# Sample-state reads, K=32 updates and decay matmuls issued in pieces inside the projection tiles of a hybrid recurrent decoder trunk

## The chip, the core and the metric

The kernel runs on one core of one Trainium2 chip. The metric is the device time in microseconds of one launch. The core has a tensor engine (TensorE, PE in the rows; PEld is its weight load), a vector engine (VectorE, DVE), a scalar engine (ScalarE, ACT), and a queue that issues the weight transfers (SyncE, SP). Each runs its own list of instructions in order and waits on semaphores that the others raise. TensorE's clock has two levels, 1.2 and 2.4 GHz; the profile gives the granted one as a share of 2.4 GHz.

## What is computed

One inference step of a two-layer decoder trunk with model width 1024, for a prompt of 512 tokens and, beside it, 8 sampled sequences of 4 tokens with recurrent states of their own. The weights are shared, so the kernel works on 512 + 32 = 544 token columns. A layer, cut to what matters here:

```python
x = x + 0.5 * swiglu(rmsnorm(x), w_ffn1_in, w_ffn1_out)
xn = rmsnorm(x)
q, k, v, gates, ... = split(xn @ w_in)
# mLSTM, 4 heads, per chunk; C is the state (DV x DK), the sample group starts from its own C0
num = (q k^T * exp(D - m)) v + s_inter * (C q)
h   = num / max(|den|, exp(-m));   C = decay * C + (v * wk)^T k
# GLA, 4 heads, per chunk; log_a = log_sigmoid(glr @ w_gla_lr2 + b) / 16 is the decay per key dimension
o = A v + (q * exp(b)) S;          S = exp(b_L) * S + (k * exp(b_L - b))^T v
# RG-LRU, 8 blocks, behind a causal convolution
merged = sum_b sigmoid(gate_b) * branch_b
x = x + merged @ w_out
x = x + 0.5 * swiglu(rmsnorm(x), w_ffn2_in, w_ffn2_out)
```

For the 8 sampled sequences every head reads the old state (`C q`, `S q`: a 128x128 matrix against 4 columns, for each sequence and each half of the 256 value dimensions) and updates it (an outer product over the 32 sample tokens).

## The kernel before

Activations lie transposed, features on the partitions, tokens in the columns. A projection is made block by block: a weight block of 1024 x 256 is loaded (SyncE), split by ScalarE (`wh`, L703) and VectorE (`wl`, L968) into two halves, and multiplied in three passes. `tile` (L358) makes one output tile of 128 features by 544 tokens: 8 k steps of 3 passes of 2 column halves, 48 records of 272 columns. `pair_block` issues the two tiles of a block; `after_first` is a callback between them. `value_tiles` (L432) makes the value projection with the tokens on the partitions. Two accumulators, `stream_a` and `stream_b`, alternate; VectorE's `take` empties them. Other matmuls, plain f32, which show as two records each, write to `Q` (`mix`), four banks of 512 columns.

The order of the work is written out by hand, per engine, and is the same in each of the 4 heads of a branch.

An mLSTM head on TensorE has four blocks. First block: queries and keys; second: values. Then come the scores with small matmuls (L489 to L499). Third block (output gates): a tile, `updates` (L506, the products of the four chunks for the chunk states), a tile. Then the waits for the chunk states (`a_c`) and for the sample states (`a_cs`), `over_chunks(2)` (L515 and L517, the denominators, 128 columns each), and for both value halves the product of the sample scores (L524, 32 columns) and the reads of the sample states (L457: 8 matmuls of 4 columns, 16 records), then the small ones of the denominator (L524, L528, L529) and the outputs of the chunks (`over_chunks(0)`, `over_chunks(1)`). Fourth block (branch gates): a tile, `mean` (column sum L472 and two `sample_updates`, L465, each two K=32 matmuls of 256 columns), a tile. Then a second column sum, and the last two pairs of updates, each after a wait for VectorE to have emptied the bank (`head_samples`).

A GLA head begins with the two decay matmuls (L555, K=16), which wait for the root of the head before (`root_done`, ScalarE's L787), since they write to the banks from which it reads. Then come queries and keys, values, a tile, the scores over eight levels in a ring of four banks (L577 to L589, emptied by VectorE's L1308 and L1311), a tile, the chunk updates (L595), a tile, the wait for the chunk states (`b_c`) and the sample states (`b_cs`), two sample reads (L601 and L457), the outputs (L608 and L610), one pair of updates, the last tile, and the other three pairs around a column sum.

VectorE makes the chunk states in `states` (L1135 for the first chunk, L1137 for the next three) after `take_gate` and, in GLA, after a `split_lo` of the next weight block. `sample_states` (L1147) applies the updates to the sample states.

Of the kernel before, what the change touches and what calls it, by code (L numbers as in the profile page):

```python
# [27 lines left out]
P = 128  # L28
# [3 lines left out]
T = 512  # L32
# [13 lines left out]
NL = len(LEVELS)  # L46
NLS = 2
# [40 lines left out]
class Chain:  # L88
# [31 lines left out]
def trunk(nc, x_T, w_up1, w_down1, w_mix, w_gates, w_o, w_up2, w_down2, vec, b_if, w_lr2, w_ra, w_ri, consts, level_masks,  # L120
          m0, c0, n0, s0, h0, conv0, o_y, o_pc, o_pm, o_ps, o_ph, o_pconv,
          o_sc, o_sn, o_sm, o_ss, o_sh, o_sconv, rows_dram):
    with ExitStack() as ctx:
# [229 lines left out]
        def _(pe):  # L353
# [121 lines left out]
            def mlstm_head(L, i):  # L475
# [32 lines left out]
                pair_block(n + 2, t + 4, 0, updates)  # L508
# [11 lines left out]
                pe.wait_ge(a_c, B * NC + NC)  # L520
                over_chunks(2)
                pe.wait_ge(a_cs, B * 32 + 32)
                for v in range(3):
                    pe.matmul(Q[:, 3, v * NS:(v + 1) * NS], val[0:NS, NC, v * P:(v + 1) * P], wS[0:NS, sm],  # L524
                              start=True, stop=False, skip_group_check=True)
                    if v < 2:
                        sample_states(3, v, v * NS, lambda s_, v_: CS[:, s_, v_ * P:(v_ + 1) * P])
                pe.matmul(Q[:, 3, 2 * NS:3 * NS], ones[:], qn[:], start=False, stop=True, skip_group_check=True)  # L528
                pe.matmul(Q[:, 3, 3 * NS:3 * NS + SEQS], Kts[:], Ex[0:NS, T + TS - 1:N:TS],  # L529
# [16 lines left out]

            def gla_head(L, i):
# [4 lines left out]
                pe.wait_ge(b_lr, B * 16 + 16)  # L552
                pe.wait_ge(root_done, L * (2 * HEADS) + HEADS + 1 + i)
                for h in range(2):
                    mm = pe.matmul(Q[:, h, 0:HALF], lr2[64:80, :], xg[64:80, h * HALF:(h + 1) * HALF],  # L555
                                   start=True, stop=True)
                mm.then_inc(b_z, 1)
                pair_block(n, t, 0)
# [37 lines left out]

                def outputs():
                    pe.wait_ge(b_c, B * NC + NC)
                    pe.wait_ge(b_cs, B * 16 + 16)
                    for v in range(2):  # L600
                        pe.matmul(Q[:, 2, v * NS:(v + 1) * NS], val[0:NS, NC, v * P:(v + 1) * P], wS[0:NS, sm],  # L601
                                  start=True, stop=False, skip_group_check=True)
                        sample_states(2, v, v * NS, lambda s_, v_: CS[:, s_, v_ * P:(v_ + 1) * P])
# [993 lines left out]
```

## Time and profile before

| what | value |
|---|---|
| median of 3 runs | 3452.79 us (3448.68 to 3452.84) |
| the profiled execution | 3447.87 us |
| its span, first to last instruction | 3446.1 us |
| TensorE busy | 3320.0 us, 96% |
| VectorE busy | 1891.7 us, 55% |
| ScalarE busy | 1014.6 us, 29% |
| mean granted clock of TensorE | 0.96 |

The span holds, for each of two layers, a feed-forward part, the gates, four mLSTM heads, four GLA heads, the LRU pairs, the output projection and a second feed-forward part. The heads of the first layer lie at about 460 to 1093 us, those of the second at about 2174 to 2790. In rows, a duration is that of the records as the profile models them; as matmuls overlap in the pipeline, the distance between two starts tells better what a piece of work takes.

### The profile page before, as it was taken

The page shows a single profiled execution, that of the slowest core. Times are in us where ns is not written, and L with a number is a line of the kernel's source. Part 1 is how long each engine was busy: PE and PEld are TensorE (multiplying, and loading weights), DVE is VectorE, ACT ScalarE, POOL GpSimd, SP SyncE. Part 2 cuts the span into 40 slices and gives each one's busy share as a digit, 9 for nine tenths or more (in the row PEclk, how much of TensorE's full clock was granted, in tenths as well). Part 3 has the DMA queues.
Part 4 walks back from the last instruction along what each step waited for, and adds up shares of the span by engine and source line. Part 5 has one row for each costly group of instructions (what it writes and reads, how often), then busy time and mean ns, then how long its engine had stood idle before and what let it go on. Part 6 is the DMA issues. An engine that isn't in the chain of part 4 may idle for free.

```text
span 3446.1 us, 59571 instructions
## 1 busy us (share of the span) xinstructions
PE 3320.0 (96%) x25040; PEld 3245.3 (94%) x25040; DVE 1891.7 (55%) x2523; ACT 1014.6 (29%) x962; POOL 0.4 (0%) x9
## 2 busy tenths in 40 slices
PE   7999999999999889999999999999999998899997
PEld 7999989989999889999999999899899998899997
DVE  5434455556767775434444345555666677654344
ACT  4212322222332553212232123222332245432122
POOL 0000000000000000000000000000000000000000
PEclk9999989999999999999999999999999999999999
DMA  3222222232222122222222222222222222222222
GB/s 128 84 101 81 90 77 88 93 110 85 75 76 81 68 73 84 83 91 85 79 93 82 95 84 87 89 108 104 75 77 85 75 72 78 74 87 74 97 76 72
DMA packets 52053, 294.27 MB, mean 85 GB/s; under 512 B 9080, under 2 KB 12280, under 8 KB 23032
## 3 DMA queue, kind: packets, MB, share of 16 engines
q1 hardware_dynamic: 37296, 242.48, 20.6%
q10 hardware_dynamic: 14672, 50.60, 4.0%
q8 instruction: 60, 0.98, 0.1%
q14 instruction: 25, 0.20, 0.0%
HBM read 271.55 MB, written 21.50 MB: 85 GB/s over the span
## 4 chain that ended last, share of the span: by engine, by line
PE 80%; DVE 9%; ACT 6%; issue 4%; DMA 1%; DVEq 0%; ACTq 0%
PE stream_b L358 32%; PE stream_a L358 32%; PE stream_a L432 5%; PE mix L457 2%; ACT wh L703 2%; PE stream_b L432 1%; PE mix L465 1%; PE mix L515 1%; PE mix L608 1%; DVE wl L968 1%; PE mix L517 1%; PE mix L506 1%; DVE wS L1311 1%; DMA out_o_ss<-CS 1%; DVE rstd L993 1%
## 5 line engine op out<-in xcount | busy, mean ns | idle before, releaser
L703 ACT ACTIVATE wh<-stage 128x2048 fp32r<-128x2048 f32 (+2 forms) x246 | 436.2, 1774 | 814.8 <-PE stream_b L358 590.3
L968 DVE TENSOR_TENSOR wl<-stage,wh 128x2048 fp32r<-128x2048 f32 (+2 forms) x248 | 525.9, 2121 | 170.7 <-ACT wh L703 152.8
L358 PE MATMUL stream_a<-xh,wh 128*128 128x272 f32 x2560 | 553.1, 298 | 62.8 <-DVE lxs L1358 32.0
L358 PE MATMUL stream_a<-xl,wh 128*128 128x272 f32 x2560 | 542.0, 294 | 0.0
L358 PE MATMUL stream_a<-xh,wl 128*128 128x272 f32 x2560 | 542.0, 294 | 0.0
L358 PE MATMUL stream_b<-xh,wh 128*128 128x272 f32 x2560 | 536.7, 291 | 2.3 <-DVE xg L1073 2.3
L358 PE MATMUL stream_b<-xl,wh 128*128 128x272 f32 x2560 | 529.7, 288 | 0.0
L358 PE MATMUL stream_b<-xh,wl 128*128 128x272 f32 x2560 | 527.7, 288 | 0.0
L358 PEld LDWEIGHTS stream_a<-xh,wh 128*128 128x128 f32 x2560 | 417.1, 195 | 74.9 <-DVE lxs L1358 33.7
L358 PEld LDWEIGHTS stream_a<-xh,wl 128*128 128x128 f32 x2560 | 416.5, 195 | 0.0
L358 PEld LDWEIGHTS stream_b<-xh,wh 128*128 128x128 f32 x2560 | 403.4, 188 | 11.4 <-issue 5.3
L358 PEld LDWEIGHTS stream_a<-xl,wh 128*128 128x128 f32 x2560 | 413.5, 195 | 0.0
L358 PEld LDWEIGHTS stream_b<-xh,wl 128*128 128x128 f32 x2560 | 402.3, 189 | 0.0
L358 PEld LDWEIGHTS stream_b<-xl,wh 128*128 128x128 f32 x2560 | 399.6, 189 | 0.0
L959 DVE TENSOR_TENSOR us<-stream_b,rstd 128x544 f32<-128x544 f32 x88 | 63.8, 725 | 446.3 <-PE stream_b L358 446.1
L752 ACT ACTIVATE sg<-gs 128x544 f32<-128x544 f32 x88 | 58.3, 662 | 405.7 <-DVE gs L959 405.7
L432 PE MATMUL stream_a<-wh,xh 128*128 128x256 f32 x512 | 145.9, 285 | 6.1 <-DVE qT L959 6.1
L432 PE MATMUL stream_a<-wh,xl 128*128 128x256 f32 x512 | 146.6, 286 | 0.0
L358 PE MATMUL stream_a<-hl,wh 128*128 128x272 f32 x704 | 145.7, 288 | 0.0
L358 PE MATMUL stream_b<-hl,wh 128*128 128x272 f32 x704 | 145.7, 288 | 0.0
L432 PE MATMUL stream_a<-wl,xh 128*128 128x256 f32 x512 | 145.5, 284 | 0.0
L358 PE MATMUL stream_a<-hh,wh 128*128 128x272 f32 x704 | 145.5, 288 | 0.0
(304 smaller groups left out, 4767.4 us busy)
## 6 DMA issues: line engine op xcount, KB each, us to landing
stage<-in_w_up SPq DMA_DIRECT2D x88, 1024.0 KB, 4.8
stage<-in_w_mix SPq DMA_DIRECT2D x88, 1024.0 KB, 4.8
stage<-in_w_down SPq DMA_DIRECT2D x32, 768.0 KB, 4.2
stage<-in_w_down SPq DMA_DIRECT2D x32, 640.0 KB, 3.9
seven<-rows_scratch ACTq DMA_DIRECT2D x8, 1088.0 KB, 8.0
CS<-in_c ACTq DMA_DIRECT2D x8, 1024.0 KB, 4.6
out_o_sc<-CS ACTq DMA_DIRECT2D x8, 1024.0 KB
CS<-in_s ACTq DMA_DIRECT2D x8, 1024.0 KB, 4.8
```

What stands on the lines that cost most here:

```text
L358: mm = [pe.matmul(out(h), a(h), b(h), start=f, stop=z) for h in range(2)]
L432: mm = pe.matmul(out, a[:, k, tok:tok + C], b[:, j, k * DV:(k + 1) * DV], start=f, stop=z)
L457: mm = pe.matmul(Q[:, b_, out_col + s_ * TS:out_col + (s_ + 1) * TS], lhs_of(s_, v), qs[:, T + s_ * TS:T + (s_ + 1) * TS], start=False, st ...
L465: mm = pe.matmul(Q[:, b_, e * DV:(e + 1) * DV], Kws[:, 2 * pair_ + e, :], val[0:NS, NC, 0:DV], start=True, stop=True)
L506: pe.matmul(Q[:, c, 0:DV + P], Kw[:, c, :], val[:, c, :], start=True, stop=True).then_inc(a_u, 1)
L515: mm = pe.matmul(Q[:, v, sl], val[:, c, vs], wS[:, sl], start=True, stop=c == 0)
L517: mm = pe.matmul(Q[:, v, sl], Cst[:, c - 1, vs], qs[:, sl], start=False, stop=True)
L608: mm = pe.matmul(Q[:, v, sl], val[:, c, vs], wS[:, sl], start=True, stop=c == 0)
L703: act.activation(wh[:, slot, 0:width], stage[:, slot, 0:width], ACT.Copy).then_inc(hi_done, 1)
L752: act.activation(sg[:], gs[:], ACT.Silu).then_inc(silu_done, 1)
L959: ins = tt_(halves(dst), banks(pair[slot]), rs2, ALU.mult)
L968: tt_(wl[:, slot, 0:width], stage[:, slot, 0:width], wh[:, slot, 0:width].bitcast(F32), ALU.subtract).then_inc(split_done, 1)
```

## The change

It moves matmuls on TensorE; none is added and none is taken away. `pair_block` gets lists of (k, callback) pairs for its two tiles: the tile is issued up to k step k, then the callback's matmuls, then the tile goes on.

- mLSTM: the first sample read goes into the second tile of the third block, after 6 k steps, with both waits (sample states, chunk states). The second read and the denominators of the samples follow after `over_chunks(2)`. Of the four pairs of updates, the first stays in `mean`; the second and third are issued inside the next tile after 2 and 6 k steps; the fourth stays behind the column sum.
- GLA: the decay matmuls are issued after 3 k steps of the head's first tile, with their waits. The sample reads go into the first tile of the fourth block, after 3 and 6 k steps, the first with the waits for sample states and chunk states. The second and third pair of updates go into the last tile after 4 and 7 k steps, the fourth stays behind the column sum.
- The results of the sample reads lie in the last 128 columns of bank 3 (`SM`) instead of at the start of bank 3 or 2. In GLA VectorE applies the second pair after the sum of squares and the third between the steps of the last gate; the banks of the pairs alternate anew.

```diff
+SM = DV + P
...
-            def pair_block(n, t, j, after_first=None):
+            def pair_block(n, t, j, after_first=None, inside=((), ())):
                 block_ready(n)
-                tile(t, 0, KT, 2 * P, 0, weights=(wh[:, j], wl[:, j]))
-                if after_first:
-                    after_first()
-                tile(t + 1, 1, KT, 2 * P, P, weights=(wh[:, j], wl[:, j]))
+                for e in range(2):
+                    done = 0
+                    for k, between in inside[e]:
+                        tile(t + e, e, KT, 2 * P, e * P, weights=(wh[:, j], wl[:, j]), ks=range(done, k))
+                        between()
+                        done = k
+                    tile(t + e, e, KT, 2 * P, e * P, weights=(wh[:, j], wl[:, j]), ks=range(done, KT))
+                    if after_first and e == 0:
+                        after_first()
...
-                pair_block(n + 2, t + 4, 0, updates)
+                def sample_out(v):
+                    if v == 0:
+                        pe.wait_ge(a_cs, B * 32 + 32)
+                        pe.wait_ge(a_c, B * NC + NC)
+                    pe.matmul(Q[:, 3, SM + v * NS:SM + (v + 1) * NS], val[0:NS, NC, v * P:(v + 1) * P],
+                              wS[0:NS, sm], start=True, stop=False, skip_group_check=True)
+                    if v < 2:
+                        sample_states(3, v, SM + v * NS, lambda s_, v_: CS[:, s_, v_ * P:(v_ + 1) * P])
+
+                pair_block(n + 2, t + 4, 0, updates,
+                           ((), ((KT - 2, lambda: sample_out(0)),)))
...
-                pe.wait_ge(a_c, B * NC + NC)
                 over_chunks(2)
-                pe.wait_ge(a_cs, B * 32 + 32)
-                for v in range(3):
...
+                sample_out(1)
+                sample_out(2)
...
                     sample_updates(0, 2, a_us)
-                    sample_updates(1, 3, a_us)
-
-                pair_block(n + 3, t + 6, 1, mean)
+
+                def third():
+                    pe.wait_ge(head_samples, taken + 1)
+                    sample_updates(2, 2, a_us)
+
+                pair_block(n + 3, t + 6, 1, mean, ((), ((2, lambda: sample_updates(1, 3, a_us)), (6, third))))
                 pe.wait_ge(a_sqs, B + 1)
                 column_sum(hsq[:, 0], 0, a_var)
-                for e in (2, 3):
-                    pe.wait_ge(head_samples, taken + (e - 1))
-                    sample_updates(e, e, a_us)
+                pe.wait_ge(head_samples, taken + 2)
+                sample_updates(3, 3, a_us)
...
-                pe.wait_ge(b_lr, B * 16 + 16)
-                pe.wait_ge(root_done, L * (2 * HEADS) + HEADS + 1 + i)
...
-                pair_block(n, t, 0)
+                def decays():
+                    pe.wait_ge(b_lr, B * 16 + 16)
+                    pe.wait_ge(root_done, L * (2 * HEADS) + HEADS + 1 + i)
...
+                pair_block(n, t, 0, inside=(((3, decays),), ()))
...
+                def sample_out(v):
+                    if v == 0:
+                        pe.wait_ge(b_cs, B * 16 + 16)
+                        pe.wait_ge(b_c, B * NC + NC)
...
                 def outputs():
-                    pe.wait_ge(b_c, B * NC + NC)
-                    pe.wait_ge(b_cs, B * 16 + 16)
-                    for v in range(2):
...
-                    sample_updates(0, 3, b_us)
-
-                pair_block(n + 3, t + 6, 1, outputs)
+                    sample_updates(0, 2, b_us)
+
                 taken = L * (8 * HEADS) + i * 4 + (4 * HEADS + 1)
+                def second():
+                    pe.wait_ge(b_h, B + 1)
+                    sample_updates(1, 3, b_us)
+                def third():
+                    pe.wait_ge(head_samples, taken + 1)
+                    sample_updates(2, 2, b_us)
+
+                pair_block(n + 3, t + 6, 1, outputs,
+                           (((3, lambda: sample_out(0)), (6, lambda: sample_out(1))), ((4, second), (7, third))))
                 pe.wait_ge(b_sqs, B + 1)
-                sample_updates(1, 2, b_us)
-                pe.wait_ge(head_samples, taken + 1)
-                sample_updates(2, 3, b_us)
                 column_sum(hsq[:, 0], 0, b_var)
                 pe.wait_ge(head_samples, taken + 2)
-                sample_updates(3, 2, b_us)
+                sample_updates(3, 3, b_us)
...
-                sample_states(eb, 0, 3, b_us, B, number)
+                sample_states(eb, 0, 2, b_us, B, number)
                 square_sum(b_sq, B, b_sqs)
+                sample_states(eb, 1, 3, b_us, B, number)
                 take_gate(L, i, t + 7, 1, 1, acts + 3, "branch", gcol + 1,
-                          between=lambda: (sample_states(eb, 1, 2, b_us, B, number),
-                                           sample_states(eb, 2, 3, b_us, B, number)))
+                          between=lambda: sample_states(eb, 2, 2, b_us, B, number))
                 split_lo(n + 5, 1, 2 * D)
-                sample_states(eb, 3, 2, b_us, B, number)
+                sample_states(eb, 3, 3, b_us, B, number)
```

## Rows read from the trace of the kernel before

**Rows 1.** The page: busy us per engine; then the chain that ended last.

```profile
PE 3320.0 (96%) x25040; PEld 3245.3 (94%) x25040; DVE 1891.7 (55%) x2523; ACT 1014.6 (29%) x962; POOL 0.4 (0%) x9
...
PE 80%; DVE 9%; ACT 6%; issue 4%; DMA 1%; DVEq 0%; ACTq 0%
```

**Rows 2.** Timeline, TensorE, mLSTM head: start us, us, line, out<-in, shape, count.

```profile
572.83 0.39 PE L517 MATMUL mix<-qs,Cst 128*128 128x128 f32 x2
...
573.48 1.95 PE L457 MATMUL mix<-qs,CS 128*128 128x4 f32 x16
...
575.69 3.58 PE L457 MATMUL mix<-qs,CS 128*128 128x4 f32 x16
...
583.57 0.63 PE L517 MATMUL mix<-qs,Cst 128*128 128x128 f32 x2
```

**Rows 3.** Windows, mLSTM reads: stretch, us, PE busy (records), clock, DMA share, GB/s.

```profile
571.49:586.42 14.93, 14.93 (x86) 0.66 0.22 79
...
sum 117.58, PE 117.58; mean PE 14.70
```

**Rows 4.** Windows, GLA: from the chunk updates to the end of the outputs.

```profile
978.22:997.08 18.86, 18.79 (x122) 0.82 0.17 63
...
2597.61:2614.86 17.25, 17.19 (x123) 0.90 0.19 68
...
sum 148.87, PE 148.49; mean PE 18.56
```

**Rows 5.** Windows, GLA: L555 and the tile behind it.

```profile
764.11:774.16 10.05, 10.05 (x52) 0.69 0.58 212
...
2549.45:2556.67 7.22, 7.22 (x52) 1.00 0.73 193
...
sum 76.56, PE 76.55; mean PE 9.57
```

**Rows 6.** Waits of TensorE: who waited for whom, us in total, times, longest.

```profile
PE mix L555 <- ACT hsq L787: 12.6, 8, 2.5
PE mix L506 <- DVE Kws L1209: 9.9, 8, 1.7
```

**Rows 7.** Timelines, VectorE and TensorE, mLSTM: last chunk states, second tile's start.

```profile
565.10 2.09 DVE L1137 SCALAR_TENSOR_TENSOR Cst<-Cst,seven,mix 128x384 f32<-128x384 f32 x3
...
565.18 0.71 PE L358 MATMUL stream_b<-xh,wh 128*128 128x272 f32 x2
```

**Rows 8.** Timelines, ScalarE and TensorE, end of a GLA head.

```profile
926.18 0.71 ACT L787 ACTIVATE hsq<-mix,eps_t 128x544 f32<-128x544 f32 x1
...
921.54 1.99 PE L465 MATMUL mix<-val,Kws 32*128 32x256 f32 x8
```

**Rows 9.** Timelines, VectorE and TensorE, GLA: split, chunk states, first sample read.

```profile
981.68 2.29 DVE L968 TENSOR_TENSOR wl<-stage,wh 128x2048 fp32r<-128x2048 f32 x1 [1.08 <-ACT wh L703]
...
984.44 1.70 DVE L1137 SCALAR_TENSOR_TENSOR Cst<-Cst,sd,mix 128x256 f32<-128x256 f32 x3
...
986.19 0.40 PE L601 MATMUL mix<-wS,val 32*128 32x32 f32 x2
```

**Rows 10.** Timelines, all engines, GLA: from the decay bias to the first level.

```profile
930.90 0.79 DVE L1259 TENSOR_SCALAR seven<-mix,vectors 128x544 f32<-128x544 f32 x1 [0.78 <-DVE Hh L1342]
...
936.20 0.75 ACT L697 ACTIVATE seven<-seven,one_t 128x544 f32<-128x544 f32 x1
...
938.24 0.72 DVE L1263 SCALAR_TENSOR_TENSOR seven<-seven 128x544 f32<-128x544 f32 x1
...
954.92 1.23 DVE L1108 TENSOR_TENSOR val<-stream_a,rstdT 128x1024 f32<-128x1024 f32 x1 [1.61 <-PE stream_a L432]
...
960.97 0.07 DVE L1295 MEMSET t<- 128x8 f32 x1
...
966.08 0.69 DVE L1308 TENSOR_TENSOR wS<-mix,ident 128x512 f32<-128x512 f32 x1
...
963.57 1.05 PE L577 MATMUL mix<-qT,kT 128*128 128x128 f32 x8
```

More of the change, by code:

```diff
@@ L518, in over_chunks @@
                     return mm
-                pe.wait_ge(a_c, B * NC + NC)
                 over_chunks(2)
-                pe.wait_ge(a_cs, B * 32 + 32)
-                for v in range(3):
[L524 to L529, printed above, removed]
+                sample_out(1)
+                sample_out(2)
+                pe.matmul(Q[:, 3, SM + 2 * NS:SM + 3 * NS], ones[:], qn[:], start=False, stop=True,
+                          skip_group_check=True)
+                pe.matmul(Q[:, 3, SM + 3 * NS:SM + 3 * NS + SEQS], Kts[:], Ex[0:NS, T + TS - 1:N:TS],
                           start=True, stop=True).then_inc(a_den, 1)
@@ L550, in gla_head @@
                 t = L * LAYER_TILES + i * HEAD_TILES + (TILE_MIX + GATE_TILES + HEADS * HEAD_TILES)
-                pe.wait_ge(b_lr, B * 16 + 16)
-                pe.wait_ge(root_done, L * (2 * HEADS) + HEADS + 1 + i)
[L554 to L557, printed above, removed]
-                pair_block(n, t, 0)
+                def decays():
+                    pe.wait_ge(b_lr, B * 16 + 16)
+                    pe.wait_ge(root_done, L * (2 * HEADS) + HEADS + 1 + i)
+                    for h in range(2):
+                        mm = pe.matmul(Q[:, h, 0:HALF], lr2[64:80, :], xg[64:80, h * HALF:(h + 1) * HALF],
+                                       start=True, stop=True)
+                    mm.then_inc(b_z, 1)
+                pair_block(n, t, 0, inside=(((3, decays),), ()))
                 block_ready(n + 1)
@@ L595, in gla_head @@
                     pe.matmul(Q[:, c, 0:DV], Kw[:, c, :], val[:, c, 0:DV], start=True, stop=True).then_inc(b_u, 1)
-                def outputs():
-                    pe.wait_ge(b_c, B * NC + NC)
-                    pe.wait_ge(b_cs, B * 16 + 16)
-                    for v in range(2):
-                        pe.matmul(Q[:, 2, v * NS:(v + 1) * NS], val[0:NS, NC, v * P:(v + 1) * P], wS[0:NS, sm],
-                                  start=True, stop=False, skip_group_check=True)
-                        sample_states(2, v, v * NS, lambda s_, v_: CS[:, s_, v_ * P:(v_ + 1) * P])
+                def sample_out(v):
+                    if v == 0:
+                        pe.wait_ge(b_cs, B * 16 + 16)
+                        pe.wait_ge(b_c, B * NC + NC)
+                    pe.matmul(Q[:, 3, SM + v * NS:SM + (v + 1) * NS], val[0:NS, NC, v * P:(v + 1) * P],
+                              wS[0:NS, sm], start=True, stop=False, skip_group_check=True)
+                    sample_states(3, v, SM + v * NS, lambda s_, v_: CS[:, s_, v_ * P:(v_ + 1) * P])
+                def outputs():
                     for v in range(2):
@@ L1223, in mlstm_head @@
                 dve.wait_ge(a_den, B + 1)
-                for sl, den in ((slice(0, T), Q[:, 2, :]), (slice(T, N), Q[:, 3, 2 * NS:3 * NS])):
+                for sl, den in ((slice(0, T), Q[:, 2, :]), (slice(T, N), Q[:, 3, SM + 2 * NS:SM + 3 * NS])):
                     link(stt(tg[:, sl], den, -1.0, EM[:, sl], ALU.mult, ALU.max))
@@ L1228, in mlstm_head @@
                 link(tt_(nS[:, 1, :], nS[:, 0, :], SI[:, T + TS - 1:N:TS], ALU.mult))
-                link(tt_(Hh[:, :, T:N], Q[:, 3, 0:2 * NS].rearrange("p (v t) -> p v t", v=2),
+                link(tt_(Hh[:, :, T:N], Q[:, 3, SM:SM + 2 * NS].rearrange("p (v t) -> p v t", v=2),
                          spread(tg[:, T:N].unsqueeze(1), 1, 2), ALU.mult))
-                link(tt_(nS[:, 1, :], nS[:, 1, :], Q[:, 3, 3 * NS:3 * NS + SEQS], ALU.add))
+                link(tt_(nS[:, 1, :], nS[:, 1, :], Q[:, 3, SM + 3 * NS:SM + 3 * NS + SEQS], ALU.add))
                 dve.wait_ge(a_out, B + 1)
@@ L1333, in gla_head @@
                 dve.tensor_copy(Hh[:, :, 0:T], Q[:, 0:2, :])
-                dve.tensor_copy(Hh[:, :, T:N], Q[:, 2, 0:2 * NS].rearrange("p (v t) -> p v t", v=2)).then_inc(b_h, 1)
-                sample_states(eb, 0, 3, b_us, B, number)
+                dve.tensor_copy(Hh[:, :, T:N], Q[:, 3, SM:SM + 2 * NS].rearrange("p (v t) -> p v t", v=2)).then_inc(b_h, 1)
+                sample_states(eb, 0, 2, b_us, B, number)
                 square_sum(b_sq, B, b_sqs)
+                sample_states(eb, 1, 3, b_us, B, number)
                 take_gate(L, i, t + 7, 1, 1, acts + 3, "branch", gcol + 1,
-                          between=lambda: (sample_states(eb, 1, 2, b_us, B, number),
-                                           sample_states(eb, 2, 3, b_us, B, number)))
+                          between=lambda: sample_states(eb, 2, 2, b_us, B, number))
                 split_lo(n + 5, 1, 2 * D)
-                sample_states(eb, 3, 2, b_us, B, number)
+                sample_states(eb, 3, 3, b_us, B, number)
                 link(tt_(Hh[:], Hh[:], Gm[:], ALU.mult))
```

## The prediction

> **What bounds the kernel now.** I read the busy shares and the chain of waits first: TensorE is busy 96% of the span and carries 80% of the chain [rows 1]. So time is won only where TensorE stands idle, or where it runs the same instructions more slowly. Second, the timeline of TensorE inside an mLSTM head: sixteen sample-state reads (a 128x128 state against 4 columns) take 1.95 us, the next sixteen, just the same work, 3.58 us, and two pairs of 128-column records take 0.39 and 0.63 us [rows 2]. Third, windows cut by stage, which give the granted clock beside the busy time. The stage of those reads shows a mean clock of 0.66 with TensorE busy all the time [rows 3]: the clock fell from 2.4 to 1.2 GHz inside a run of few-column matmuls, without idleness, and came back while 128-column ones ran. I take the same view of the GLA heads, for the stage from the chunk updates to the outputs [rows 4] and for the start of a head [rows 5]. Fourth, TensorE's waits: 12.6 us in all before the decay matmuls of L555, which wait for the square root of the head before, and 9.9 us before L506 [rows 6].
>
> **The change, part by part** (16 heads: 8 mLSTM, 8 GLA; prices per head, then times 8).
>
> *mLSTM, the sample reads.* The stretch from the first L515 to the next tile takes 117.58 us in the eight heads, 14.70 each [rows 3]. At the full clock it would take about 10.1: 42 records of 128 columns at 0.112 (4.7), two reads of 2.2 each (573.48 to 575.69, by the starts, the small product between them included [rows 2]) and 1.0 for three small ones. The fall costs 4.6. The change puts the first read inside the projection tile before, after 6 of its 8 k steps, so that 12 dense records and 14 of 128 columns stand between the two reads. The wait that it brings along is free: the last of the four chunk states ends at 565.10 + 2.09 = 567.2, and TensorE comes to k step 6 at 565.18 + 36 x 0.13 = 569.9 [rows 7]. What stays together is the second read, the third value product, L528 and L529: 3.1 us of few columns, where 4.4 and then another 1.0 stood. No row has a run of 3.1 us, so its price lies between nothing and today's 4.6. GLA heads show what the shortest fall costs: 17.25 us at a mean clock of 0.90, 18.86 at 0.82 [rows 4], a step of 1.6. I take 2.0, a little over one such step, because 3.1 is nearer to 4.4 than to nothing. Three more changes between tile and small matmuls cost 0.1 each (a tile of 48 records ends 7.22 - 1.11 = 6.1 us after small matmuls [rows 5], and 48 x 0.125 = 6.0 inside a row of tiles). Gain 4.6 - 2.0 - 0.3 = 2.3, in all **-18**. Moving two of the four K=32 updates into the next tile costs nothing more: they wait for banks that VectorE has emptied some microseconds earlier.
>
> *GLA, the start of a head.* L555 and the tile behind it take 76.56 us in eight heads; the one head without a fall takes 7.22 [rows 5]. Three k steps now stand between the K=32 updates and the decay matmuls, and two of the three pairs of updates that stood here are inside the tile before. I expect no fall here; that one head had none with a gap of 1.3 us. 76.56 - 8 x 7.22 = 19 is the most that this gives, nothing the least, and I take all of it. The wait hardly shrinks. ScalarE ends the root 5.35 us after the last tile (926.18 + 0.71, the tile ending at 921.54 [rows 8]); up to there TensorE now has 1.1 (sum) + 1.06 (one pair) + 2.35 (18 records) = 4.5 us of work instead of 4.1. So 0.9 us stay of 1.25, and about 1.2 of 2.5 in the first head of each layer: 12.6 becomes 7.8, -5. With 0.1 for the switch: **-23**.
>
> *GLA, the wait that moves.* This is the part that speaks against the change. The first read now stands after 3 k steps of the tile behind the chunk updates, and it takes with it the wait for all four chunk states. VectorE makes these states only after the gate, and after a 2.29 us split that waits for ScalarE: the split starts at 981.68 and the states end at 984.44 + 1.70 = 986.14 [rows 9]. In the kernel before, TensorE comes to this wait at the end of the whole tile and starts on the read at 986.19 [rows 9], just in time. In the changed kernel it comes there thirty records of the tile earlier, at 986.19 - 30 x 0.13 = 982.25. Nothing in VectorE's order is changed ahead of the states. So TensorE stands for 3.9 us, with thirty tile records, both reads and the outputs queued behind it, and VectorE's take of the outputs behind those: 8 x 3.9 = **+31**.
>
> *GLA, the clock around that wait.* Today this stretch takes 148.87 us in eight heads [rows 4]; at the full clock 17.25 - 1.6 = 15.65 each, so the falls cost 23.7. Afterwards an idle gap of 3.9 us runs straight into a read of 2.2 us. The longest gap before L555, 2.5 us [rows 6], stands ahead of one of the slow stretches, 10.05 us at 0.69 [rows 5]. I count on a fall in every head. Its price lies between one step (1.6) and an mLSTM head's 4.6. I take 4.5, because read, three dense k steps and second read follow each other too closely for the clock to settle: 36 - 23.7 = +12, and two switches, +1.6: **+14**.
>
> *GLA, VectorE's chain to the scores.* Without the low clock at the head's start TensorE reaches its scores earlier than VectorE is used to. Counted from the end of the last tile, VectorE adds the decay bias at 930.90 - 921.54 = 9.4, perhaps 0.7 earlier since two pairs of sample updates are off its way; the logarithm is done 6.05 later; from there to the end of the products it is 961.04 - 938.24 = 22.8, less 1.6 of waiting for the value tile; then 5.1 to the first level [rows 10]. That is 41 to 41.8. TensorE gets to its scores at 36.6: 4.5, 0.9 idle and 1.1 for the decays, 30 records (3.8) and the 26.3 of the next tile, the values and the tile behind them (963.57 - 938.24, and 1.0 in which VectorE took the first tile). Today 966.08 - 963.57 = 2.5 lie between the two [rows 10]; then 4.4 to 5.2, which the ring of four banks passes on. If every wait inside the chain shrinks along (0.7 for ScalarE's table load, 0.4 for the gate's tile), it is 3.3. I take 0.9 more than today, nearer to that end, since these waits are TensorE's lateness, too: **+7**; the K=32 updates in the last tile add two switches, **+1.6**.
>
> Sum: -18 - 23 + 31 + 14 + 7 + 1.6 = **+12.6 us**. The profiled execution took 3447.87 us (span 3446.1), the median of the runs is 3452.79, 5 us more; the profile would give 3460, and for the median I forecast **3465 us**.
>
> A rule of the Trainium skill bears on this. What the rows show is a fall during 4.4 us of back-to-back four-column matmuls, TensorE never idle [rows 2, 3]. The page "TensorE: Matmul & The Clock Gate", section "Why this matters for your kernels", advises against idle gaps between bursts of matmuls and names idleness as what costs the clock in mid-kernel. By it the new gap in GLA is the thing to avoid, and the trace agrees; but spreading the mLSTM reads would bring nothing, and there the trace differs and the measured rows decide.
>
> **The rivals.**
> *The clock comes back quickly (faster).* If the fall after the new gap costs one step of 1.6 us instead of 4.5, the sum loses 8 x 2.9 = 23 and becomes -11: **3442 us**. For it: three of the eight GLA heads get away with one step (one of them stands in [rows 4]). Against it: they had no gap. It is decided by whether the three k steps behind the first read already run at 2.4 GHz.
> *The wait isn't there.* If the chunk states were done when TensorE reaches the third k step, the GLA stage would take 15.85 instead of 24.25 us: 8 x 8.4 = 67 less, **3398 us**. Only another order on VectorE or ScalarE than in [rows 9] could bring it, and that is not touched.
> *VectorE becomes the bound of the GLA heads.* My chain to the scores comes from a head in which TensorE was late; at its upper end, or with 1.5 us more per head, it is 12 us more: **3477 us**. It starts to cost when the first level is read more than 2.5 us after the scores begin.
> *Spreading does not help mLSTM.* If 3.1 us of few columns still cost today's 4.6 us, the -18 becomes +2: **3485 us**. The idleness rule would give that, too.
>
> **How the numbers follow.** Forecast 0.54, quick clock 0.16, no wait 0.06, VectorE 0.14, no gain in mLSTM 0.10. A measurement of this kernel tells about 0.2% (7 us) from no change, so the bounds are 3446 and 3460. The forecast with its own range of 3452 to 3476 gives 0.38 to slower, 0.15 to same, 0.01 to faster; quick clock 0.10 faster, 0.06 same; no wait 0.06 faster; the last two 0.24 slower. Together: faster 0.17, same 0.21, slower 0.62. The range takes in both ends of the clock's price in GLA and of the mLSTM price: 3442 to 3484; it leaves out the case without the wait and the tails.
>
> **What would show it.** In the changed kernel's waits of TensorE a new row for the first GLA read, released by VectorE's chunk states, with about 31 us in eight times. In the windows: a mean clock of the mLSTM stage above 0.66, and the GLA stage from the updates to the outputs near 24 us instead of 18.6. L555 and its tile near 7.3 us in nearly all heads, with 0.9 us of idle time before L555. I am wrong if the row for the chunk states is missing, if the clock is back within the first dense piece after the gap, or if mLSTM heads keep the full clock, or lose it as before.

## The result, and the profile after

| | kernel before | changed kernel |
|---|---|---|
| median of 4 runs, us | 3450.73 (3447.02 to 3452.84) | 3469.35 (3468.54 to 3474.69) |
| profiled execution, us | 3447.87 | 3469.87 |
| its span, us | 3446.1 | 3468.1 |
| mean granted clock | 0.960 | 0.966 |

The change makes the kernel slower: ratio 1.0058, 95% interval 1.0046 to 1.0070. One execution of the kernel of experiment 3 was slow (6367.94 us) and is left out of that kernel's time and ratio. The clock is up and the time is up, too: what was won in clock is less than what TensorE now waits. The page of the changed kernel says it in three lines that answer to [rows 1]: TensorE's busy time fell by 3.6 us, the span grew by 22.0, and VectorE has a larger part of the chain.

```profile
span 3468.1 us, 59563 instructions
...
PE 3316.4 (96%) x25040; PEld 3230.1 (93%) x25040; DVE 1890.1 (54%) x2523; ACT 1013.5 (29%) x962; POOL 0.4 (0%) x9
...
PE 77%; DVE 11%; ACT 6%; issue 4%; DMA 1%; DVEq 0%; ACTq 0%
```

TensorE's waits in the changed kernel (who waited for whom, us in total, times, longest), beside [rows 6]. The first is the LRU behind the GLA heads, 32.0 us before; the second is new; L572 are the decay matmuls, L555 before:

```profile
PE stream_a L359 <- DVE lxs L1386: 34.4, 8, 6.3
PE mix L620 <- DVE Cst L1165: 30.2, 8, 3.8
...
PE mix L572 <- ACT hsq L815: 7.5, 8, 1.0
```

One such wait in TensorE's timeline and, below, VectorE's at the same time (start, us, instruction; in brackets the idle time before it). After 18 records of the tile TensorE stands for 3.82 us; VectorE meanwhile makes the split and then the chunk states, in the order of [rows 9]. The read behind the gap takes 3.43 us and the next pairs of dense records start 0.45 to 0.60 us apart, where those before the gap started 0.25 apart: the clock is down.

```profile
890.08 0.41 PE L359 MATMUL stream_a<-xh,wl 128*128 128x272 f32 x2
890.34 0.41 PE L359 MATMUL stream_a<-xl,wh 128*128 128x272 f32 x2
894.57 0.40 PE L620 MATMUL mix<-wS,val 32*128 32x32 f32 x2 [3.82 <-DVE Cst L1165]
894.90 3.43 PE L463 MATMUL mix<-qs,CS 128*128 128x4 f32 x16
898.19 0.80 PE L359 MATMUL stream_a<-xh,wh 128*128 128x272 f32 x2
898.79 0.66 PE L359 MATMUL stream_a<-xh,wl 128*128 128x272 f32 x2
899.25 0.65 PE L359 MATMUL stream_a<-xl,wh 128*128 128x272 f32 x2
```

```profile
890.06 2.29 DVE L996 TENSOR_TENSOR wl<-stage,wh 128x2048 fp32r<-128x2048 f32 x1 [1.08 <-ACT wh L731]
...
892.82 1.70 DVE L1165 SCALAR_TENSOR_TENSOR Cst<-Cst,sd,mix 128x256 f32<-128x256 f32 x3
```

Windows over the GLA stage from the chunk updates to the end of the outputs, changed kernel (stretch, us, TensorE busy, granted clock, DMA share, GB/s), beside [rows 4]: 198.01 us, where the kernel before has 149.42 by the same cuts.

```profile
801.01:825.05 24.04, 20.43 (x123) 0.79 0.14 50
...
972.51:999.84 27.33, 23.50 (x123) 0.69 0.13 43
...
2514.36:2536.76 22.40, 18.79 (x123) 0.85 0.15 53
...
sum 198.01, PE 167.83; mean PE 20.98
```

The start of a GLA head, from the end of the last updates to the second tile, changed kernel. It answers to [rows 5] and the 12.6 us of [rows 6] together: 76.6 + 12.6 = 89.2 us before, 71.4 now. Five heads keep the full clock, three do not.

```profile
922.65:930.97 8.32, 7.41 (x52) 1.00 0.41 98
...
2548.50:2558.46 9.96, 8.98 (x53) 0.83 0.49 130
...
sum 71.44, PE 63.98; mean PE 8.00
```

The mLSTM heads. Since one read has moved, a stage that holds both reads is compared: from the chunk updates to the outputs. First the kernel before, then the changed one. A stage of 23.8 us (22.24 in the fifth head, the first of layer 2) has become one of 19.25, 20.8, 22.4 or 23.9, at a clock of 1.00, 0.92, 0.85 or 0.79: -19.4 us in eight heads. A stretch at the lower clock is called a fall from here on.

```profile
484.25:508.10 23.85, 23.85 (x142) 0.79 0.14 51
...
2189.40:2211.64 22.24, 22.24 (x142) 0.85 0.16 55
...
2423.32:2447.14 23.82, 23.82 (x142) 0.79 0.14 50
sum 189.11, PE 189.11; mean PE 23.64
```

```profile
559.76:579.01 19.25, 19.25 (x142) 1.00 0.08 21
634.41:656.79 22.38, 22.38 (x142) 0.85 0.15 53
712.23:733.07 20.84, 20.84 (x142) 0.92 0.15 51
2192.64:2216.58 23.94, 23.94 (x142) 0.79 0.15 51
...
sum 169.71, PE 169.70; mean PE 21.21
```

What follows in an mLSTM head, from the outputs to the last updates (the head's tail), went the other way, with no fall in either kernel (before, then changed): two cuts of a tile, and four pairs of updates that stand alone where they stood in twos, cost 6.1 us in eight heads.

```profile
sum 143.21, PE 143.21; mean PE 17.90
```

```profile
sum 149.34, PE 149.34; mean PE 18.67
```

### The profile page after: what moved, and what is told of

The parts are those of the page before. It is cut to its first block, busy times and chain, and to the rows that moved or that the text cites. A ratio compares the mean times of both kernels' runs of the same rounds, so it can differ in the third digit from the quotient of the medians.

```text
span 3468.1 us, 59563 instructions
## 1 busy us (share of the span) xinstructions
PE 3316.4 (96%) x25040; PEld 3230.1 (93%) x25040; DVE 1890.1 (54%) x2523; ACT 1013.5 (29%) x962; POOL 0.4 (0%) x9
## 4 chain that ended last, share of the span: by engine, by line
PE 77%; DVE 11%; ACT 6%; issue 4%; DMA 1%; DVEq 0%; ACTq 0%
PE stream_b L359 32%; PE stream_a L359 31%; PE stream_a L433 4%; ACT wh L731 2%; PE mix L463 2%; PE mix L471 2%; PE stream_b L433 1%; PE mix L532 1%; DVE wl L996 1%; PE mix L512 1%; DVE wS L1339 1%; PE mix L534 1%; PE mix L595 1%; PE mix L629 1%; DVE rstd L1021 1%
## 5 line engine op out<-in xcount | busy, mean ns | idle before, releaser
L359 PE MATMUL stream_a<-xh,wh 128*128 128x272 f32 x2560 | 560.4, 301 | 65.4 <-DVE lxs L1386 34.4
L359 PE MATMUL stream_b<-hh,wh 128*128 128x272 f32 x704 | 145.7, 288 | 0.0
```

The costliest lines, as they stand in the source:

```text
L359: mm = [pe.matmul(out(h), a(h), b(h), start=f, stop=z) for h in range(2)]
```

## The experiments

Each ratio is against runs of the kernel before on the same chip; kernels that ran on different chips are compared by their ratios. Windows come from one execution of each kernel, and executions of one kernel lie up to 16 us apart (3411.32 to 3427.23 us in experiment 4). Where nothing else is said, the edit is to the changed kernel.

**1. The moved wait.** Three kernels take the wait and the reads apart. In the first, VectorE makes the chunk states earlier.

```diff
+                def chunk_states():
+                    for c in range(NC):
+                        states(c, DV, lambda c_: eb[:, c_ * C + C - 1:(c_ + 1) * C], lambda c_: c_, b_u, b_c, B * NC)
+
-                take_gate(L, i, t + 5, 1, 1, acts + 1, "silu", None)
+                take_gate(L, i, t + 5, 1, 1, acts + 1, "silu", None, between=chunk_states)
                 split_lo(n + 4, 0, 2 * D)
-                for c in range(NC):
-                    states(c, DV, lambda c_: eb[:, c_ * C + C - 1:(c_ + 1) * C], lambda c_: c_, b_u, b_c, B * NC)
```

> The changed kernel, with the four chunk states of a GLA head made by VectorE right behind the take of the tile, ahead of the gate and of the 2.29 us split. Nothing of TensorE's program is changed. The states then end some 3.3 us after the tile (0.7 for the take, 2.4 for the four states), and TensorE comes to the first read 0.9 + 18 x 0.13 = 3.2 us after it. Theory (the moved wait and the low clock behind its gap make the loss): the wait row of 30.2 us falls below 3 us, and the stage from the chunk updates to the outputs goes from 24.75 us a head to between 16.3 (no fall of the clock) and 17.9 (one step of 1.6): about -58 us, 39 to 44 us faster than the kernel before (ratio 0.988). Rival (the reads lower the clock by themselves, gap or not): only the gap of 3.8 us goes, the stage stays at 21, the kernel comes out 10 us faster than before (0.997).

Measured: 3410.07 us against 3452.53, ratio 0.9876 (0.9860 to 0.9893). The row of the wait is gone. The same stage in windows:

```profile
802.39:818.03 15.64, 15.64 (x123) 1.00 0.21 76
...
957.84:978.14 20.30, 20.30 (x123) 0.75 0.16 58
...
sum 139.12, PE 139.12; mean PE 17.39
```

58.9 us less than in the changed kernel, with the same list of instructions on TensorE. Only 30.2 of them were the wait; 28.7 were clock. The rival is out, though half of the heads still have falls.

In the second kernel the reads go back behind the tile, with their waits.

```diff
                 def outputs():
+                    for v in range(2):
+                        sample_out(v)
...
-                           (((3, lambda: sample_out(0)), (6, lambda: sample_out(1))), ((4, second), (7, third))))
+                           ((), ((4, second), (7, third))))
```

> The changed kernel, with both sample reads of the GLA heads and their two waits back behind the whole tile, ahead of the outputs; decays and K=32 updates stay inside the tiles. Theory (the place of the reads is what costs): the wait for the chunk states is gone or under 2 us in all, the stage from updates to outputs is back at 18.7 us a head instead of 24.75, -48 us: 3451 + 18.6 - 48, about 30 us faster than the kernel before (ratio 0.991). Rival (what costs in GLA is the splitting of tiles by K=32 updates and decays, or VectorE's chain to the scores): the kernel stays slower than before, at +5 us or more.

Measured: 3417.36 us, ratio 0.9903 (0.9886 to 0.9919); the stage sums to 139.94 us. The theory holds. The kernel is 35 us faster than the one before, where 30 were expected: the stage took 17.3 us in most heads and not the 18.7 of the kernel before, with the same matmuls in it.

The third is the second with the two waits (`states_done`) left inside the tile; the reads stand behind it.

```diff
-                           ((), ((4, second), (7, third))))
+                           (((3, states_done),), ((4, second), (7, third))))
```

> The changed kernel with the wait for the chunk states left after 3 k steps of the tile, and both sample reads moved behind the tile: the gap without the reads in it. The stage from updates to outputs was 17.49 us without gap and with the reads behind the tile, 24.75 with both. Theory (the gap lowers the clock once, and the reads right behind it keep it low): 17.5 + 3.8 + 1.6 to 2.0 = 23 us a head, 44 us more than without the gap in all, and 14 less than in the changed kernel: slower than the kernel before by about 5 us (ratio 1.0015). Rival 1 (the gap has no clock price, the reads make it): 21.3, ratio 0.998. Rival 2 (the gap alone makes all of it): 24.75, as the changed kernel, 1.0055.

Measured: 3462.38 us, ratio 1.0030 (1.0020 to 1.0040). Wait and windows:

```profile
PE stream_a L359 <- DVE Cst L1171: 30.2, 8, 3.8
```

```profile
805.47:829.65 24.18, 20.57 (x123) 0.79 0.14 49
891.18:913.98 22.80, 18.98 (x123) 0.85 0.15 52
...
sum 188.38, PE 158.18; mean PE 19.77
```

Against the second kernel the gap costs 188.38 - 139.94 = 48.4 us: 30.2 of standing and 18.2 of clock, 2.3 a head. With the reads inside, it is 198.01 - 139.12 = 58.9: 30.2 and 28.7, 3.6 a head. The gap came out a little dearer than expected, and both rivals are out: it has a clock price of its own, and a read right behind it adds to that. The ratios say the same: the gap costs 0.0127 without the reads in it (1.0030 against 0.9903) and 0.0182 with them (1.0058 against 0.9876).

**2. The halves.** The change in the mLSTM heads alone; the GLA functions of TensorE and VectorE are those of the kernel before.

```diff
-                pair_block(n, t, 0, inside=(((3, decays),), ()))
+                pair_block(n, t, 0)
...
-                pair_block(n + 3, t + 6, 1, outputs,
-                           (((3, lambda: sample_out(0)), (6, lambda: sample_out(1))), ((4, second), (7, third))))
+                pair_block(n + 3, t + 6, 1, outputs)
```

> The kernel before with the change in the mLSTM heads alone; the GLA heads are those of before. Theory (spreading the reads lets the clock stay up for most of the stage): updates to outputs 20.8 us a head instead of 23.84, the tail with the K=32 updates 18.67 instead of 17.90, together 8 x -2.25 = -18 us against the kernel before (ratio 0.995). Rival (few-column matmuls cost the same wherever they stand, only idleness costs the clock): 0 to +6 us (1.000 to 1.002).

Measured: 3438.77 us, ratio 0.9966 (0.9954 to 0.9977): a gain of 14 us, so the rival is out. In the windows the mLSTM stage sums to 163.50 us, 25.6 under the kernel before, the tail is 6.1 over it; the GLA stage and the start of a GLA head, whose code is that of before, went from 149.42 to 154.23 and from 89.17 to 93.49. That is where the rest of the 18 went.

Then the change in the GLA heads alone, with the mLSTM functions of before.

```diff
-                pair_block(n + 2, t + 4, 0, updates,
-                           ((), ((KT - 2, lambda: sample_out(0)),)))
+                pair_block(n + 2, t + 4, 0, updates)
...
-                pair_block(n + 3, t + 6, 1, mean, ((), ((2, lambda: sample_updates(1, 3, a_us)), (6, third))))
+                pair_block(n + 3, t + 6, 1, mean)
```

> The kernel before with the change in the GLA heads alone; the mLSTM heads are those of before. Theory (the two halves add up): +35 us in the GLA heads and +2 in the wait for VectorE behind the last of them, so +37 us against the kernel before (ratio 1.0107). Rival (the mLSTM half brings nothing): +19 us, the same as the whole change (1.0055).

Measured: 3482.15 us, ratio 1.0081 (1.0065 to 1.0098): 30 us, under the 37 expected, and far above the rival's 19. The profiled execution, the slowest of four, is longer by 39.5 us than that of the kernel before, with a GLA stage of 205.46. The two halves give -14 and +30; the whole gave +19 (1.0046 to 1.0070).

**3. The start of a GLA head.** To the kernel before, only the cut for the decays.

```diff
-                pe.wait_ge(b_lr, B * 16 + 16)
...
-                pair_block(n, t, 0)
+                pair_block(n, t, 0, inside=(((3, decays),), ()))
```

> The kernel before, with the decay matmuls of the GLA heads after 3 k steps of the first tile, and nothing else of the change. In the kernel before the end of a head's updates to its second tile takes 11.15 us on average; in the changed kernel 8.93. Theory (the idle gap next to the K=32 updates lowers the clock, and three dense k steps between them keep it up): most of the 18 us is there, -12 to -18 us against the kernel before (ratio 0.995 to 0.9965). Rival (parting the K=32 updates did it): only the shorter wait, -5 us (0.9985).

Measured: 3420.01 us against 3452.69 (median of three executions), ratio 0.9895 (0.9878 to 0.9913): a gain of 33 us, where 12 to 18 were expected. The profiled execution gains 25.5. Windows over the head's start:

```profile
838.54:845.90 7.36, 7.36 (x53) 1.00 0.52 136
...
sum 59.06, PE 58.94; mean PE 7.37
```

All eight heads take 7.35 to 7.46 us, at the full clock and hardly an idle moment: 89.2 - 59.1 = 30 us. The changed kernel had 71.4. The difference lies in the K=32 updates: here two pairs still stand between the last tile and the column sum, and ScalarE's root is done before the decays are due; in the changed kernel they have moved ahead, and TensorE stands 0.9 us again. The edit takes away the idle time and parts the small matmuls at the same time, so which of the two keeps the clock up is not shown by it.

**4. What the spreading gives in mLSTM.** To the kernel with the chunk states first (experiment 1): the K=32 updates of the mLSTM heads back together, behind the tiles.

```diff
                     sample_updates(0, 2, a_us)
+                    sample_updates(1, 3, a_us)
...
-                pair_block(n + 3, t + 6, 1, mean, ((), ((2, lambda: sample_updates(1, 3, a_us)), (6, third))))
+                pair_block(n + 3, t + 6, 1, mean)
...
```

> The kernel with the chunk states first, and the K=32 updates of the mLSTM heads back behind the tiles, two pairs together, as in the kernel before; nothing else. Theory (each of the two cuts of the tile and each pair standing alone costs about 0.2 us, and no clock is won by it in the mLSTM heads): the tail behind the outputs goes from 18.67 back to 17.9 us a head, -6.2 us, ratio 0.9858. Rival (together they lower the clock at the next head's start, as in the GLA heads of the kernel before): the tail or the next head's first tile loses 1.6 us or more in most heads, +6 us, ratio 0.989.

Measured: 3419.75 us, ratio 0.9900 (0.9884 to 0.9915). By the ratios that is 8 us slower than with the updates cut (0.9876, 0.9860 to 0.9893), though the two intervals overlap a little. The tail came back to 17.91 as expected. But the stage of the reads, to which nothing had been done, lost its gain in the traced execution (3425.44 us, 6 above the median):

```profile
718.16:742.10 23.94, 23.94 (x142) 0.79 0.14 49
...
sum 188.40, PE 188.40; mean PE 23.55
```

188.4 us with the reads spread, 189.1 with the reads together. Neither expectation had that. A head now takes 78.6 us, as in the kernel before (78.5), and six of the eight heads have the same large fall, as seven have there. The next kernel spreads the reads further, after 3 and after 6 k steps, with the updates still together:

```diff
-                           ((), ((KT - 2, lambda: sample_out(0)),)))
+                           ((), ((3, lambda: sample_out(0)), (6, lambda: sample_out(1)))))
...
                 over_chunks(2)
-                sample_out(1)
```

> As the kernel with the mLSTM updates together, and the two long sample reads of an mLSTM head both inside the second tile, after 3 and after 6 of its 8 k steps; only the value product of the third read and the two small products stay together. Theory (the clock falls where few-column work stands together, and each read costs nothing beyond itself where dense records part them): updates to outputs 19.3 to 19.5 us in all heads instead of 20.8, 8 x -1.4 = -11 us against the kernel with the updates together, ratio 0.9826. Rival (the falls are set by something else, or the chunk states, which end 0.3 us before k step 3, are late): no gain, or up to +4 us.

Measured: 3421.15 us, ratio 0.9906 (0.9892 to 0.9920). The stage takes 19.34 to 24.01 us, 171.84 in all; and with one read less behind the tile TensorE now waits for VectorE before the column sum; in two heads the clock falls to 0.79 in the tail. The row of the wait, and the tail's windows:

```profile
PE mix L478 <- DVE wS L1259: 8.0, 8, 1.8
```

```profile
659.67:684.39 24.72, 22.92 (x121) 0.79 0.12 42
...
sum 162.80, PE 154.85; mean PE 19.36
```

So more spreading did not bring an even 19.3, and the rival's "no gain" is what was measured. (The traced execution is the slowest of four, 9 us above the next: 3430.09 against 3421.21.) If the fall depends on the moment at which the stage comes, any change of the head's length should move it. To the kernel before, a column sum done twice:

```diff
                     pe.wait_ge(a_h, B + 1)
+                    for h in range(2):
+                        pe.matmul(Q[:, h, 0:HALF], ones[:], wS[:, h * HALF:(h + 1) * HALF], start=True, stop=True)
                     column_sum(wS, 0, a_mean)
```

> The kernel before, with the column sum over an mLSTM head's outputs done twice (two more pairs of 272-column records, the same result): 1.0 us more TensorE work at 2.4 GHz in each of the 8 mLSTM heads, 15 us behind the sample reads; nothing else. Theory A (what stands together in the reads' stage sets the fall): the stage keeps its 23.84 us, the kernel is 8 us slower (ratio 1.0023). Theory B (the fall also depends on when the stage comes: heads of 78.5 us meet it at the same point each time, heads of another length do not): the stage differs from head to head and is under 23 us on average, the kernel comes out between 0 and 8 us slower or even faster (0.998 to 1.0015).

Measured: 3444.11 us against 3453.41, ratio 0.9972 (0.9963 to 0.9981). More work, and 9 us less time. The stage's windows:

```profile
484.36:508.21 23.85, 23.85 (x142) 0.79 0.14 51
563.81:584.55 20.74, 20.74 (x142) 0.92 0.17 57
640.09:662.34 22.25, 22.25 (x142) 0.85 0.15 53
...
2182.97:2205.22 22.25, 22.25 (x142) 0.85 0.16 55
...
sum 176.77, PE 176.76; mean PE 22.10
```

The first head, which no doubled sum precedes, has the 23.85 us of the kernel before, at the same place. Of the seven later ones, moved by the added work, six take 1.5 to 3.1 us less for the same matmuls; the fifth, 22.24 before, stays at 22.25. Theory A is out. The same edit in the kernel with spread reads and updates together:

> The kernel with the chunk states first and the mLSTM K=32 updates together (in which the spread reads' stage took 23.66 us a head, hardly less than the 23.84 before the change), with the same doubled column sum: 1.0 us more work in each mLSTM head. Theory A (packing sets the fall; the K=32 updates inside the tile were what kept it away): stage stays at 23.7, +8 us, ratio 0.9923. Theory B (the spread reads fall less, but only where the head's length moves them to another point each time): the stage comes to about 20.8 us, as in the changed kernel, 8 x (1.0 - 2.9) = -15 us in spite of the added work, ratio 0.9857.

Measured: 3410.35 us, ratio 0.9878 (0.9863 to 0.9893). By the ratios that is 8 us faster than without the added sums (0.9900); the intervals overlap a little.

```profile
561.79:581.03 19.24, 19.24 (x142) 1.00 0.08 22
636.58:658.93 22.35, 22.35 (x142) 0.85 0.14 53
...
sum 166.61, PE 166.61; mean PE 20.83
```

Theory B's 20.8 is met. The four sums make a square: reads together 189.1, and 176.8 with the sum twice; reads spread 188.4, and 166.6. In these four executions spreading gives 0.7 us at the old length of a head and 10.2 at the new one. Other traces fit: with the reads together and the old length the stage sums to 187.44 us in experiment 2 (the GLA heads alone) and 192.48 in experiment 3, with the reads spread and the updates cut to between 163.50 and 171.28 in the changed kernel and five kernels with its mLSTM heads. But the ratios do not show the difference: the doubled sum is worth 0.0028 with the reads together and 0.0022 with them spread. So it is shown that the length of a head moves the falls; how much spreading gives at each length is not.

**5. A version that beats both.** The mLSTM heads of the changed kernel; in the GLA heads the decays and reads inside the tiles, the chunk states first (the edit of experiment 1), and the K=32 updates together as before the change.

```diff
-                           (((3, lambda: sample_out(0)), (6, lambda: sample_out(1))), ((4, second), (7, third))))
+                           (((3, lambda: sample_out(0)), (6, lambda: sample_out(1))), ()))
                 pe.wait_ge(b_sqs, B + 1)
+                sample_updates(1, 3, b_us)
+                pe.wait_ge(head_samples, taken + 1)
+                sample_updates(2, 2, b_us)
...
```

> The mLSTM heads of the changed kernel; in the GLA heads the decay matmuls after 3 k steps, the chunk states first on VectorE and both reads inside the tile as in the kernel with the states first, but the K=32 updates behind the tiles, as in the kernel before. Theory: a GLA head's start takes 7.4 us as with the decays alone (8.9 in the changed kernel, of which 0.9 idle), its tail 11.35 instead of 11.74, its stage from updates to outputs 15.65 to 17.4: 608 to 620 us in the eight heads instead of 656; with -14 to -18 from the mLSTM heads about 3390 us, ratio 0.980 to 0.985. Rival (without the cuts of the tile the falls come back at another point of the head): no better than the kernel with the states first, 0.9876 or above.

Measured: 3399.70 us, ratio 0.9844 (0.9830 to 0.9857), within what was expected by the ratio, 10 us above it by the time; the rival's 0.9876 lies outside the interval. The head starts sum to 62.35 us, the tails to 90.84 (93.96 in the changed kernel), the stage to 137.70:

```profile
875.14:890.78 15.64, 15.64 (x123) 1.00 0.20 75
...
2703.75:2722.53 18.78, 18.78 (x123) 0.82 0.18 63
sum 137.70, PE 137.70; mean PE 17.21
```

## Why the forecast held, and where its steps were off

The forecast was 3465 us and slower; the median is 3469.35. The sum was +12.6 us, the span grew by 22.0. By its steps, for eight heads each:

| step | forecast, us | measured, us |
|---|---|---|
| mLSTM: reads, updates | -18 | -13.3 (stage -19.4, tail +6.1) |
| GLA: head start | -23 | -17.7 |
| GLA: the moved wait | +31 | +30.2 |
| GLA: clock around it | +14 | 198.0 - 149.4 - 30.2 = +18.4 |
| GLA: chain to the scores | +7 | 118.0 - 116.4 = +1.6 |
| GLA: cuts for the updates | +1.6 | 93.96 - 90.78 = +3.2 |
| LRU: wait for VectorE | none | +2.4 |

These add up to 24.8; the remaining -2.8 were not traced.

The lower four rows of the table are worked out from windows cut alike in both kernels: the stage from the updates to the outputs, from the scores to the updates, from the outputs to the last update, and the row of the LRU's wait.

*The moved wait* was right in place, releaser and size: 3.82 us in the timeline against 3.9 worked out from [rows 9]. VectorE's order settles it, and experiment 1 shows it: with the states ahead of the split it is gone.

*The clock around it.* The mechanism was right, the price too low: clean, the stage takes 15.63 us; (198.01 - 30.2) / 8 - 15.63 = 5.3 us a head, where 4.5 was taken out of 1.6 to 4.6; the stage came to 24.75 where 24.25 was forecast. The rival in which the clock comes back quickly is out: the dense records behind the read start 0.45 us apart and more. The gap by itself costs 2.3 a head in clock (experiment 1). Here the rule on idle gaps that the prediction takes from the Trainium skill (page "TensorE: Matmul & The Clock Gate", section "Why this matters for your kernels") agrees with the trace.

*mLSTM.* The price that was taken for a spread read, 2.0 us a head, is the mean that was measured (21.21 - 19.25 = 1.96), though the single heads lost nothing, 1.6, 3.1 or 4.7, and the reason given for it does not hold as it stands. The prediction let the fall follow from the few-column work that stands together. Experiment 4 has the same spread reads at 23.55 us, and the reads together at 22.10. The new length of a head is a cause of its own, which the prediction did not have; in the one execution traced without the longer tail, spreading gave next to nothing, and there the rival "spreading does not help mLSTM" would be true. How the gain divides between spreading and length stays open. What was plainly mis-sized is the tail: moving the updates into the tile was put at nothing, and is 0.77 a head. In the changed kernel's timeline a cut costs 0.2 (the records on both sides of a pair start 0.35 and 0.36 us apart from their neighbours, not 0.25), and a pair that stands alone takes 1.06 us by the starts, where two together take 1.92. By itself this was a loss; that it moved the next stage to a better moment was luck.

*GLA head start.* The idle time came out as worked out (7.5 against 7.8 us, 0.9 in most heads). The step that failed is the clock: three of eight heads still fall, at 1.5 to 1.6 each. Nor is that number fixed by the instructions: the same GLA starts kept the full clock in all eight heads of experiment 2's second kernel (65.12 us). And the prediction saw only one side of moving the updates. It counted that the wait would hardly shrink, but not that the two pairs were the cover that would have ended it: with them left in place the start takes 59 us instead of 71 (experiment 3).

*Chain to the scores.* Mis-sized: 1.6 us instead of 7. VectorE reads the first level 2.47 to 3.11 us after the scores begin, 2.48 to 2.53 before, where 3.4 was forecast: for the most part its chain came earlier along with TensorE, more than the prediction allowed. VectorE met TensorE elsewhere instead, at the LRU behind the last GLA head, where TensorE now has two pairs less to do after the last tile; that row grew by 2.4 us, and the prediction had no step for it. In experiment 5, with these pairs back behind the tile, the row is at 31.9 us again.

Left open: the first read could also be freed of its wait for the chunk states, which it does not use; nor does it write to the columns from which VectorE makes them. But the last chunk's product lies in bank 3, to which the read writes, and the Trainium skill's page "PSUM — Partial Sum Buffer", section "PSUM bank collisions raise a hardware error", says that TensorE writing and VectorE reading in one bank, on the same partitions and at once, is an error whatever the columns. No run here shows that, and it was not tried.

## What to carry to other kernels

When a matmul is moved forward, carry its waits along in the estimate: compare the time at which the producer ends with the time at which the engine will now get there, to a tenth of a microsecond, and look whether the producer's own list can be turned round; here moving two lines on VectorE was worth three times the loss (59 us against 19). Leave small work where it covers a wait, even if it looks like clutter. And where the granted clock moves, test a stage's gain with an edit elsewhere that only shifts it, before the gain is put down to the edit.

## What the runs showed of the hardware

TensorE's clock fell with TensorE busy all the time (22.38 of 22.38 us at 0.85), and whether it fell, and how far, was not set by the stage's instructions alone: the same 142 records took 19.25, 20.84, 22.38 or 23.94 us in heads of one execution. The first mLSTM head, with the same instructions ahead of it, also differs between executions: 19.25 us in experiment 2's first kernel, 20.83 in the changed kernel, 23.95 in experiment 1's third. About 0.9 us of added work (a tail of 18.80 us for 17.90), 6 us behind the stage's end, took the stage from 23.64 to 22.10 us, the mean of eight heads. The heads of 78.5 us of the kernel before had met the large fall seven times in eight. That the moment at which the stage comes is part of the cause is shown by that run: six of the seven heads that were moved changed, without a change to their instructions, and the kernel came out 9 us faster. What it is in that moment that decides, these runs do not tell. The Trainium skill's page "TensorE: Matmul & The Clock Gate", section "Part 1: The HAM clock gate (the "warmup" mystery)", says that the monitor behind the clock runs freely, whenever the kernel begins, and draws from it that the clock's rise at a kernel's start varies; the trace agrees as far as a fall in mid-kernel, too, comes and goes with the time at which a stage begins. For GLA it is the same on a smaller scale: the stage went from 149.4 to 154.2 us with its code untouched, when only the mLSTM heads changed.
